# Masking the values instead of the keys in the HGRN2 sample update

**Profiler page.** The page is one execution under the profiler, slowest core; times in us unless marked ns, Lnnn a source line. Parts: engine busy times, 40 slices in busy tenths (PEclk is TensorE's granted clock), DMA queues, the critical chain, the costliest instruction groups (busy, mean ns, idle before and its releaser), DMA issues.

```text
span 1738.4 us, 32148 instructions; the slowest of 8 cores (1707.3 to 1738.4 us)
## 1 busy us (share of the span) xinstructions
PE 1523.3 (88%) x10791; PEld 853.2 (49%) x10970; DVE 1234.8 (71%) x1916; ACT 1154.3 (66%) x1799; POOL 317.1 (18%) x265
## 2 busy tenths in 40 slices
PE   5999798899989999789689989989888889988598
PEld 4444354544655555445334445544555455545355
DVE  4666569847888767846677878946777786868556
ACT  4788739837878667736467848846777775668424
POOL 1000000023343314200365410011212011111000
PEclk8999999989999999899899999989999999989699
DMA  9223721166585455665446371065766577654633
GB/s 195 37 32 43 116 43 26 26 109 79 69 123 101 66 64 92 127 158 108 106 96 124 71 139 26 2 100 71 123 121 121 122 145 134 97 126 100 131 65 114
DMA packets 230869, 162.97 MB, mean 94 GB/s; under 512 B 8547, under 2 KB 222863, under 8 KB 230646
## 3 DMA queue, kind: packets, MB, share of 16 engines
q0 software_dynamic: 114448, 80.26, 35.0%
q1 hardware_dynamic: 116262, 80.66, 16.8%
HBM read 205.65 MB, written 35.82 MB: 139 GB/s over the span
## 4 chain that ended last, share of the span: by engine, by line
PE 54%; DMA 13%; ACT 11%; DVE 11%; issue 9%; POOL 2%; DVEq 0%; ACTq 0%; SPq 0%; POOLq 0%; another core or an unknown queue 0%
PE pb L868 19%; PE pb L1050 6%; PE pb L1260 5%; PE pb L1200 4%; PE pb L1389 4%; DMA hs_S<-sc 3%; DMA cs<-hs_S 3%; DMA wb<-ab_w_in 3%; DMA wb<-ab_w_out 2%; PE pb L987 2%; PE pb L858 2%; PE pb L1018 1%; ACT L63 1%; DMA y_p<-yo 1%; DVE c_U L2505 1%
## 5 line engine op out<-in xcount | busy, mean ns | idle before, releaser
L868 PE MATMUL pb<-xnT,wb 128*128 128x512 bf16 x2349 | 555.8, 388 | 34.7 <-DVE hs_S L2492 8.0
L868 PEld LDWEIGHTS pb<-xnT,wb 128*128 128x128 bf16 x2432 | 236.0, 99 | 309.4 <-issue 58.8
L63 ACT ACT_TABLE_LOAD x179 | 229.7, 1283 | 3.1
L1050 PE MATMUL pb<-mixT,wb 128*128 128x512 bf16 x497 | 116.0, 385 | 10.4 <-DMA wb<-ab_w_out 7.4
L1389 PE MATMUL pb<-wb,xnT 128*128 128x256 bf16 x1024 | 119.6, 273 | 4.9 <-ACT rstd L1569 1.5
L1260 PE MATMUL pb<-xnT,wb 128*128 128x512 bf16 x499 | 119.3, 379 | 0.8
L1200 PE MATMUL pb<-mixT,wb 128*128 128x512 bf16 x459 | 108.4, 391 | 8.3 <-DVE mixT L2543 4.0
L1389 PEld LDWEIGHTS pb<-wb,xnT 128*128 128x128 bf16 x1024 | 99.7, 98 | 24.0 <-issue 7.2
L2597 POOL DMA_DIRECT2D wb<-c_w_in x64 | 57.0, 896 | 262.1 <-PE pb L858 108.8
L1826 ACT ACTIVATE plesg<-pb 128x512 f32<-128x512 f32 x64 | 37.9, 595 | 91.3 <-PE pb L1260 82.4
L2505 DVE SCALAR_TENSOR_TENSOR c_U<-c_U,c_sce,pb 128x128 f32<-128x128 f32 x224 | 77.7, 347 | 24.4 <-DVE c_U L2505 1.4
(11 more groups left out here) (339 smaller groups left out, 3280.1 us busy)
## 6 DMA issues: line engine op xcount, KB each, us to landing
wb<-c_w_in POOLq DMA_DIRECT2D x64, 512.0 KB, 10.5
wb<-ab_w_in POOLq DMA_DIRECT2D x18, 1024.0 KB, 12.5
hs_S<-sc SPq DMA_DIRECT2D x32, 512.0 KB, 5.6
cs<-hs_S SPq DMA_DIRECT2D x32, 512.0 KB, 4.9
xin<-xp SPq DMA_DIRECT2D x4, 2048.0 KB, 13.2
wb<-ab_w_out POOLq DMA_DIRECT2D x8, 1024.0 KB, 13.2
wb<-ple_gate POOLq DMA_DIRECT2D x8, 1024.0 KB, 8.7
wb<-c_w_out POOLq DMA_DIRECT2D x8, 1024.0 KB, 10.3
```

What stands on the lines that cost most here:

```text
L63: self.engine.preload_act_table_set(self.plan[n])
L868: i = T.matmul(pb[:, 512 * u:512 * u + 512], lhsT=wt[:, kc, fcol:fcol + 128], rhs=xnT[:, kc, 512 * u:512 * u + 512], start=kc == 0, stop=k ...
L1050: i = T.matmul(pb[:, t0:t0 + 512], lhsT=w[:, k, (c % 4) * 128:(c % 4) * 128 + 128], rhs=mixT[:, slots[k], t0:t0 + 512], start=k == 0, stop ...
```

**Starting point.**

| | us |
|---|---|
| median of 3 runs | 1747.49 |
| range of the runs | 1741.35 to 1822.93 |
| the profiled execution's own time | 1739.5 |
| span of its slowest core | 1738.4 |
| spans of the cores | 1707.3 to 1738.4 |
| busy on the slowest core: PE / DVE / ACT / POOL | 1523.3 / 1234.8 / 1154.3 / 317.1 |

**Computes.**

```python
def layer_c(h, p, s_c, lb, norm_w, w_in, c_norm_w, w_out, ple_w, ple_g):
    u = rmsnorm(h, norm_w) @ w_in
    q, fx, v, gate = jnp.split(u, [HK_C, 2 * HK_C, 2 * HK_C + D_C], axis=-1)
    g = jnp.logaddexp(jnp.log(lb), jnp.log1p(-lb) + jax.nn.log_sigmoid(fx))
    k = (1.0 - lb) * jax.nn.sigmoid(-fx)
    o, new_c = hgrn2_scan(q * (DK_C ** -0.5), k, v, g, s_c)
...
# for one sample (one token) and one head, with S 128x128:
#   S_new = exp(g)[:, None] * S + k[:, None] * v[None, :]
#   o = q @ S_new
```

**Modification.** The values are spread over the 16 masked copies instead of the keys. The stationary operand of the outer products is then the transposed keys, the same for all samples, and the moving operand is four samples' masked values side by side, 512 columns. The masking now reads the values from SBUF in bf16 (the keys came from PSUM in float32), its 16x16 mask is bf16, and the transposed keys are copied from PSUM to the new bf16 tile `hs_k`.

```diff
-        hs_oh = r.take("hs_oh", [16, 16])
+        hs_oh = r.take("hs_oh", [16, 16], BF16)
+        hs_k = r.take("hs_k", [16, 128], BF16)
...
                     elif st == "hkv":
                         pe.wait_ge(*d_hs.at("k", h))
-                        pe.wait_ge(*d_vs.at(h // 2))
                         for u in range(2):
...
-                            for b in range(8):
-                                i = T.matmul(pb[:, b * 128:(b + 1) * 128], lhsT=hs_lm[0:16, 8 * u + b, :], rhs=hs_vs[h // 2 % 2][:, fc:fc + 128], start=True,
-                                             stop=True)
+                            for b in (0, 4):
+                                i = T.matmul(pb[:, b * 128:(b + 4) * 128], lhsT=hs_k[:], rhs=hs_lm[0:16, 8 * u + b:8 * u + b + 4, :].rearrange("p b v -> p (b v)"),
+                                             start=True, stop=True)
                             i.then_inc(*p_hs.up("kv", h, u))
...
                     elif st == "v1" and ps == 1:
                         dve.wait_ge(*p_v.at("s", h))
                         if h > 1:
-                            dve.wait_ge(*p_hs.at("kv", 2 * h - 3, 1))
+                            dve.wait_ge(*d_hs.at("k", 2 * h - 3))
...
                     elif st == "hk":
-                        dve.wait_ge(*p_hs.at("k", h))
                         if h > 0:
                             dve.wait_ge(*p_hs.at("o", h - 1))
                         dve.wait_ge(*d_hs.at("k", "oh"))
+                        dve.wait_ge(*d_vs.at(h // 2))
+                        fc = 128 * (h % 2)
+                        V.tensor_tensor(out=hs_lm[0:16], in0=hs_vs[h // 2 % 2][:, fc:fc + 128].unsqueeze(1).to_broadcast([16, 16, 128]),
+                                        in1=hs_oh[:].unsqueeze(2).to_broadcast([16, 16, 128]), op=ALU.mult).then_inc(*d_hs.up("v", h))
+                        dve.wait_ge(*p_hs.at("k", h))
                         pb = bank.of("hk", h)
-                        V.tensor_tensor(out=hs_lm[0:16], in0=pb[0:16, 0:128].unsqueeze(1).to_broadcast([16, 16, 128]), in1=hs_oh[:].unsqueeze(2).to_broadcast([16, 16, 128]),
-                                        op=ALU.mult).then_inc(*d_hs.up("k", h))
+                        V.tensor_copy(out=hs_k[:], in_=pb[0:16, 0:128]).then_inc(*d_hs.up("k", h))
                         bank.empty(dve, "hk", h)
```

**After the run.** Slower: a run takes 0.63% more time than it did.

The changed kernel took 1758.22 us (median of 10 executions; 1750.52 to 1939.22), the kernel before, timed beside it, 1745.54 us. The ratio is 1.0063, 95% interval 1.0044 to 1.0083: 0.6% slower, about 11 us. Executions in which a die showed a lower granted clock are left out of the ratio.

The account below looks back on a forecast made before the run. TensorE was taken as nearest a limit by load, its chain repeatedly leaving for the sample state's round trip. TensorE's 3 us gain less 1 us given back by the copy made 2 us off: 1745 us, between 1731 and 1757.

Parts of the forecast that it names:

- the new mask at its undisturbed time: VectorE's masking in the last layer's second pass: 2.2 us again for 2048 elements.
- no gain from bf16: VectorE's mask, repeated along the inner index: no gain expected; at the Ee row's rate, 1 us a head less, nearer 1735 us.
- the decay is left alone: Sample state hs_S, one buffer for all heads: the change leaves its transfers, decay and addition alone.
- The packed product it was held against: VectorE's Ee row, all-bf16 product of 1024 elements: 0.685 us, about half the masking's time per element.
- TensorE saves 0.19 us a half: TensorE's outer products: two 512-column matmuls take 0.43 us against 0.62 us for eight; 32 halves save 6.1 us.
- The share on the path: Chain runs through TensorE for something over half of the stretch, so half the saving counts: 3 us.
- the copy costs 0.28 us: VectorE's added 16x128 copy of the keys: estimated 0.28 us each, 4.5 us over 16 heads.
- 1 us is given back on the path: VectorE's copy, with the mask no longer waiting for the transpose: about a quarter lands on the path, 1 us.
- The strongest other way: Copy queues behind mask, state's round trip slips 2.3 us a head: 1784 us; slower by over 2% given 0.03.

**Why the prediction was wrong.**

The forecast was 1745 us, between 1731 and 1757: 2 us off. The changed kernel took 1758.22 us, 0.63% (about 11 us) more than the kernel before.

The main cause first. The mask used to read one operand from PSUM, and where GpSimd's decay of the sample states fell beside it, both ran undisturbed (1.9 us beside 2.27 us). The changed mask reads both operands from SBUF, and then it and the decay exclude each other. Mostly the mask is the one held up: in the changed kernel 28 of 128 masks (16 heads, eight cores) took over 2.5 us, up to 3.98, against none before, and the 16 masks of a core took 41.8 us instead of 36.4. In two other heads the decay stood still, behind the mask (14) or behind the mask and the product after it (13), up to 4.62 us. Long decays are not new as such: 32 of 128 took over 2.5 us in the kernel before, up to 5.08, beside other VectorE products, and 37 do now. With the mask reading SBUF, TensorE's new products and no copy the kernel was 0.54% slower (interval 0.31 to 0.78%); with the mask's source put back into PSUM and all else kept 0.05% (-0.22 to 0.32%). The profiled executions have 9.5 us of it in the stage of the heads, from the first transpose of sample keys to the last query product (407.0 to 416.5 us, mean of the cores). The Trainium skill, SBUF — State Buffer, section Who interferes with whom, says that a VectorE instruction with two SBUF inputs contends with a GpSimd instruction that reads SBUF, that their shared pair of ports is an exclusive lock, and that the order of issue decides who blocks. Both orders stand in this trace (mask 3.98 us behind a running decay, decay 4.62 us behind a running mask); but in the second the product `c_q`, which VectorE started 1.7 us after the decay's own start, also went ahead of the decay.

How this reaches the end: the PSUM bank of the transposed keys is emptied by the copy behind the mask, and TensorE's next dense matmuls wait for that bank. TensorE's waits behind mask or copy rose from 1.2 to 6.7 us over the stage (mean of the eight cores), its waits for the addition of the states, which needs the decay, did not grow (6.5 to 6.1), and all its waits together rose from 59.0 to 65.8 us. Not all of the 5.5 us is the held mask: with the mask from PSUM and the copy kept, the waits behind the copy were 3.5 us, but there all waits together were 58.9.

Point by point:

- The forecast priced the new mask at its undisturbed time, 2.2 us again, with no gain from bf16 because its operand is repeated along the inner index, and said that the decay is left alone. This is the step that failed: the overlap of mask and decay was put at nothing. The undisturbed mask was right (median 2.273 us against 2.275), but with GpSimd beside it the masks cost 5.4 us more a core, and the bank behind them came free late. On the bf16 part, the Trainium skill, VectorE: DVE Perf Modes, section What auto-detection actually checks, asks for a step of 1 or -1 in every tensor for the packed mode of 16-bit operands, and the trace agrees: this mask's step along the inner index is 0 and it ran at the float32 pace. The packed product it was held against (0.685 us for 1024 elements) takes six tenths of the mask's time per element, not about half; the forecast's sum did not use it.
- That TensorE saves 0.19 us a half (eight samples' products), 6.1 us in all, half of it on the path: wrong, a mis-measured term. The 0.62 us of eight products is seven starts 0.056 us apart and the last one's own 0.214 us in the pipeline, and it was held against the throughput (0.216 us a matmul, no tail) of a long run of matmuls. Taken alike, two matmuls of 512 columns take 0.60 us where eight of 128 took 0.61: the moved columns are 1024 a half either way. With TensorE's part alone the kernel took 1.0002 of the time (0.9971 to 1.0033). The share on the path was misread too: of the chain that ended last, from 1227 to 1640 us, TensorE's work is 33%, not over half. The Trainium skill, TensorE: Matmul & The Clock Gate, section Back-to-back issue gap, gives N / 2.4 + 2.5 ns for the gap of an isolated matmul; as an estimate by it, eight of 128 would take 0.447 us and two of 512 0.432 us, and the starts in the trace agree (0.056 us and 0.216 us apart). The same section's figures for a stream of weight loads and matmuls, about 81 and 131 ns, do not fit this trace.
- That the copy costs 0.28 us, 4.5 us in all, and that with the earlier mask 1 us is given back on the path: the size was right (0.271 us, 4.3 us). In the time it does not show: with the copy kept and the mask reading PSUM the ratio was 1.0005, stage 407.2 us against 407.0.
- The strongest other way was named as the state's round trip slipping by one mask a head, 2.3 us, to 1784 us. The side was right, the mechanism was not: the growth averages 9.5/16 = 0.6 us a head, and the copy's place behind the mask did not change when the mask read PSUM, where the loss was gone.

By heads (transpose to transpose, mean of the cores), the three in which the mask was held up on every core (0, 6 and 7) grew by 4.9 us together, and head 13, with the decay of 4.62 us, by 2.2. Head 8 grew by 2.9; there a small VectorE product just ahead of the mask was held by the decay (0.15 to 1.86 us), and with the mask from PSUM this happened too, on five cores of eight, and the head grew by 1.7. The other eleven change by -2.0 to 2.3 us and leave -0.5 together.

Keeping the two apart by a wait gives nothing back. With GpSimd waiting for the mask every mask took 2.27 us and the kernel 1.0050 of the time: TensorE's waits behind the mask fell to 1.9 us and those for the addition rose to 11.9. And the kernel before, with only that wait added behind its PSUM mask, was 0.80% slower (0.48 to 1.12%), stage 419.3 us, with 15.3 us of waits for the addition. With the mask from SBUF and the decay cut to one of 128 columns no mask took over 2.3 us and the kernel took 0.9980 of the time (0.9963 to 0.9998); what the shorter decay gives back by itself is in that number.

Two things stay open. The changed kernel's profiled execution also starts the stage 4 us later than the profiled execution before (mean of the cores, 1222.1 against 1218.0 us), where nothing was edited; the other kernels' starts lie between 1217.3 and 1221.3, so this may be the spread of single executions, and no run separates it. And the source of the mask's operand and its type (PSUM float32, SBUF bf16) were changed together in every run; that masks which meet no decay take the same time in both speaks for the source, but no run separates them.

**What to carry to other kernels.**

Before an operand is moved from PSUM to SBUF on VectorE, look at what GpSimd runs beside that instruction: an instruction with one PSUM operand can be a gap in which GpSimd gets through, and once it is given up one of the two is held, with whatever waits behind it (here TensorE, for the PSUM bank behind the mask). Price the overlap, not only the instruction by itself. Adding a wait to keep the two apart did not help here, since others wait for the decay as well. And compare groups of short matmuls by the distance of their starts, or both with their pipeline tail, never one with it and the other without.

**What the runs showed of the hardware.**

- In head 13 a 0.27 us copy from PSUM between the mask and `c_q` (`c_q` started 0.13 us after the mask's end) did not let the waiting decay through: it lasted from 1585.76 to 1590.38 us, 1.76 us of it after `c_q`, where it takes 1.9 us alone. In head 14, where a VectorE instruction that reads PSUM followed the copy, the decay ended 1.76 us after the mask.
- VectorE's `c_kt`, 1.22 us in that head before, took 2.87 us when the decay came first: the wait moved from engine to engine, and the one collision cost both.
- The mask, a product of two bf16 SBUF tensors with one repeated along the inner index, ran at the pace of the float32 PSUM form: 2273 against 2275 ns for 2048 elements.
